# Issuing the unmasked attention score products twice in a fused layer kernel

**Profile.** The page is one execution under the profiler, slowest core; times in us unless marked ns, Lnnn a source line. Parts: engine busy times, 40 slices in busy tenths (PEclk is TensorE's granted clock), DMA queues, the critical chain, the costliest instruction groups (busy, mean ns, idle before and its releaser), DMA issues.

```text
span 534.3 us, 6781 instructions; the slowest of 8 cores (526.9 to 534.3 us)
## 1 busy us (share of the span) xinstructions
PE 423.0 (79%) x2280; PEld 202.7 (38%) x2315; DVE 213.4 (40%) x302; ACT 213.9 (40%) x399; POOL 84.8 (16%) x78
## 2 busy tenths in 40 slices
PE   0311799568866778787985699999999899999994
PEld 0311644413322433333443264444444344444441
DVE  0310474953492492761663554444344011111111
ACT  3800558424775857852664443333333011111111
POOL 0420042864615113030001000100000000000000
PEclk9955799969956855855998799999999999999998
DMA  7999999200199983727691950099970222211110
GB/s 195 284 159 174 172 184 169 80 1 1 20 161 163 202 205 69 120 50 218 110 297 47 168 107 2 0 156 163 168 145 1 80 79 80 77 71 68 66 74 39
DMA packets 13953, 61.76 MB, mean 116 GB/s; under 512 B 2368, under 2 KB 4960, under 8 KB 9312
## 3 DMA queue, kind: packets, MB, share of 16 engines
q0 software_dynamic: 5728, 35.88, 40.6%
q1 hardware_dynamic: 8192, 25.45, 14.1%
HBM read 87.75 MB, written 9.45 MB: 182 GB/s over the span
## 4 chain that ended last, share of the span: by engine, by line
PE 65%; DVE 10%; DMA 9%; issue 7%; ACT 4%; POOL 4%; SPq 0%; DVEq 0%; ACTq 0%; POOLq 0%
PE ps L510 21%; PE ps L525 21%; PE ps L319 8%; DMA XB<-mod_w_p 6%; PE ps L388 4%; DMA RF<-x_p 3%; PE ps L355 3%; PE ps L370 2%; PE ps L400 2%; POOL XA L903 1%; PE ps L347 1%; DVE XB L770 1%; PE ps L275 1%; PE ps L314 1%; DVE XA L854 1%
## 5 line engine op out<-in xcount | busy, mean ns | idle before, releaser
L525 PE MATMUL ps<-XB,XA 128*128 128x512 bf16 x501 | 110.1, 380 | 2.5 <-DVE XA L871 1.9
L525 PEld LDWEIGHTS ps<-XB,XA 128*128 128x128 bf16 x512 | 50.0, 98 | 62.6 <-issue 2.4
L871 DVE TENSOR_TENSOR XA<-STG 128x512 bf16<-128x512 f32 x64 | 44.1, 692 | 65.3 <-ACT STG L667 65.3
L667 ACT ACTIVATE STG<-ps 128x512 f32<-128x512 f32 x64 | 38.2, 597 | 75.8 <-PE ps L510 73.8
L355 PE MATMUL ps<-XA,XB 64*128 64x512 bf16 x76 | 38.6, 515 | 23.1 <-ACT XB L534 13.2
L510 PE MATMUL ps<-RC,RD 128*128 128x512 bf16 x252 | 55.4, 380 | 0.2
L319 PE MATMUL ps<-RC,XA 128*128 128x512 bf16 x203 | 49.4, 398 | 2.0 <-DVE RC L808 1.4
L677 ACT ACTIVATE STG<-ps 128x1024 bf16<-128x1024 f32 x8 | 8.2, 1023 | 100.0 <-PE ps L525 100.0
L881 DVE SCALAR_TENSOR_TENSOR STG<-ps,stat,RF 128x1024 f32<-128x1024 f32 x8 | 10.3, 1284 | 94.7 <-ACT stat L681 94.7
L510 PEld LDWEIGHTS ps<-RC,RD 128*128 128x128 bf16 x256 | 25.0, 98 | 30.2
L510 PE MATMUL ps<-RC,XA 128*128 128x512 bf16 x125 | 29.8, 396 | 6.6 <-DVE RC L787 6.3
(11 more groups left out here) (159 smaller groups left out, 546.5 us busy)
## 6 DMA issues: line engine op xcount, KB each, us to landing
XB<-w_down_p POOLq DMA_DIRECT2D x8, 1024.0 KB, 22.1
XA<-mod_w_p POOLq DMA_DIRECT2D x7, 1024.0 KB, 12.3
XB<-mod_w_p POOLq DMA_DIRECT2D x4, 1024.0 KB, 21.1
RD<-w_up_p POOLq DMA_DIRECT2D x4, 1024.0 KB, 16.8
STG<-x_scratch SPq DMA_DIRECT2D x8, 512.0 KB, 3.2
y<-STG SPq DMA_DIRECT2D x8, 512.0 KB, 2.6
STG<-x_p SPq DMA_DIRECT2D x1, 2048.0 KB, 11.0
RF<-x_p SPq DMA_DIRECT2D x1, 2048.0 KB, 16.8
```

The source lines that it names most:

```text
L525: ins = pe.matmul(PS[t % 4][:, hf * 512:(hf + 1) * 512], lhsT=actT[:, c, t * 128:(t + 1) * 128], rhs=wdn[:, c, hf * 512:(hf + 1) * 512], s ...
L667: act.activation(out=RL[n % 4], in_=bank(n % 4 if n < 12 else n % 8), func=AF.Relu).then_inc(f_relu, 1)
L871: dve.tensor_tensor(out=actT[:, c, th * 512:th * 512 + 512], in0=rl, in1=rl, op=ALU.mult).then_inc(f_act, 1)
```

**Starting point.**

| what | value |
|---|---|
| time, median of 3 runs (lowest to highest) | 534.73 us (533.93 to 535.28) |
| the profiled execution: its time, its span | 535.83 us, 534.3 us |
| TensorE busy, share of the span | 423.0 us, 79% |
| VectorE, ScalarE busy | 213.4 us, 213.9 us |
| mean granted clock, share of full speed | 0.872 |
| score products (L355) | 76 matmuls, 38.6 us busy, from 111.3 to 242.0 us |
| mask products (L358) | 28 matmuls, 14.2 us busy |
| P·V products (L370) | 304 matmuls, 29.7 us busy |

**Task.**

```python
def one_block(args):
    qi, i = args
    ...
    s_loc = jnp.einsum('bqkgd,bskd->bkgqs', qi, kl).astype(jnp.float32) * scale
    s_loc = jnp.where(valid, s_loc, NEG_INF)
    s_ctx = jnp.einsum('bqkgd,bskd->bkgqs', qi, k_ctx).astype(jnp.float32) * scale
    logits = jnp.concatenate([s_loc, s_ctx, sink_logits(sink, s_loc.shape)], axis=-1)
    p = jax.nn.softmax(logits, axis=-1)
    ...
```

**Change tried.** For a unit without mask (slot is None), the score matmul is issued once more ahead of itself, with the same operands, into the same bank. Both start a new accumulation, so the second overwrites what the first wrote. Only the second one signals ScalarE.

```diff
             if k >= 3:
                 pe.wait_ge(p_ok, k - 2)
             out = bank(k % 3).rearrange("p (c n) -> p c n", c=4)
+            if slot is None:
+
+                pe.matmul(out, lhsT=kT[g * 64:(g + 1) * 64, col:col + 128], rhs=qT[g * 64:(g + 1) * 64, :, i * 128:(i + 1) * 128], start=True, stop=True)
             ins = pe.matmul(out, lhsT=kT[g * 64:(g + 1) * 64, col:col + 128], rhs=qT[g * 64:(g + 1) * 64, :, i * 128:(i + 1) * 128], start=True, stop=slot is None)
```

**Outcome.** Run time went up by 1.5%.

The kernel with the change takes 543.0 us (median of 4 runs, 541.3 to 544.34) against 534.73 us before: a ratio of 1.0154, 95% interval 1.0115 to 1.0193, so 8.3 us slower. The profiled execution after took 541.3 us, the quickest of its four, and the profiled one before 535.83 us, slower than the four timed ones; so these two traces are only 5.5 us apart in time and in span.

The account below looks back on a forecast made before the run. No single engine bounds the stretch from 108 to 249 us, a chain of waits that changes engine; 48 copies at about 0.43 us make about 21 us, of which 39%, about 8 us, reaches the end: 542 us, range 534 to 550.

Parts of the forecast that it names:

- The time of a copy: Attention stage: each added score product holds TensorE 0.31 us at full clock, 0.54 at half; about 21 us for 48.
- half-clock time, 76 of 141 us: Attention stage: clock at half in 150 to 169, 182 to 217 and 227 to 249 us; mean copy about 0.43 us.
- The share that reaches the end: Attention chain: copies lie on it as often as score products do now, 39% of 21 us, about 8 us.
- The strongest way to the other side: Attention stage: copies fill TensorE's gaps, keeping 2.4 GHz; minus 15 plus 5, about 525 us; chance of faster 0.20.
- partial gain: Attention stage: extra 64-row score products look unlikely to lift the clock, but might do so in part; no size given.

**Why the prediction was right.**

The change adds a second, overwriting score product ahead of 48 of the 76 real ones. The prediction said 542 us, within 534 to 550, with 0.72 for slower; the measured time is 543.0 us. **The main cause is that TensorE has about 16.5 us more work in the attention stage, nearly half of which reaches the stage's end, and that on the slowest cores this work does not lift its clock.** On cores whose mean clock is nearly unchanged (0.70 before, 0.69 after) the stage grows from about 137.3 to 144.9 us; the stages behind it keep their length (285.3 and 284.6 us).

- *The time of a copy.* The prediction took 0.31 us at full clock and 0.54 us at half clock, about 21 us for 48. That was too much: it read the distance from a score product to the mask product, which runs over 128 rows. In front of a product on the same 64 rows a copy holds TensorE 0.22 and 0.40 us, and TensorE's busy time grew by about 16.5 us. Cutting the copies to a quarter of their columns, with all else kept, brought them to 0.08 us at half clock and the kernel from 1.0154 to 1.0032 times the time before. The prediction's half-clock time, 76 of 141 us, also leaves out some 6 us at the stage's start (111.3 to 117.5 us at 0.50), which changes its mean by little.
- *The share that reaches the end.* The prediction took the share that the score products already had on the chain, 39%. Measured is about 45% (7.5 of 16.5 us); TensorE's waits inside the stage took up 9.6 us. The two errors, a copy too long and a share too small, nearly cancel: 8 us predicted, 8.3 measured, and that it came so close is luck. After the change the score products and their copies hold 37.8 us of the chain against 15.2, far more than the stage grew; so the earlier share was near what reached the end, but no run shows that it sets it. The share is not a constant of the kernel, either: with a third product in each place the next 17 us of work lengthened the stage by 13.4 us, as only 3.8 us of it fell into TensorE's idle time where 9.4 us of the first set had, and the kernel took 556.82 us.
- *That the signal's delay is not a cost of its own.* The prediction did not separate this. With the copies taken over all 128 rows and put behind the signal instead of in front (all but 7 of them), the time is 1.0034 times that before, against 1.0031 in front; at a clock of 0.77 the stage takes 138.1 to 139.2 us behind and 138.4 us in front. So the place does not matter there; TensorE's time does. For copies over 64 rows this was not tried.
- *The strongest way to the other side: the copies keep TensorE at 2.4 GHz, about 525 us.* It did not come, as the prediction had argued: half-row score products did not lift the clock before the change, and more of them did not either. After the change TensorE was busy for 20.00 of 20 us between 230 and 250 us on the slowest core at a granted clock of 0.50 throughout, and with three products in each place the stage's clock was 0.69. The prediction left room for a partial gain, and six of eight cores had one: their stage has 0.72 or 0.73, where one of eight had that before, and takes 142.0 to 143.2 us, about 2 us less than the two at 0.69. The spread of the times goes with the clock too: in the runs of 544.3 us the slowest cores have a whole-run clock of 0.864 or 0.865 and spans of 542.7 us, in those of 541.3 and 541.75 us 0.870 and about 540 us.
- *How near that other side was.* With the same number of copies and columns over 128 rows instead of 64, seven of eight cores showed 0.77 to 0.79 in the stage, and the kernel was 1.0031 times the time before in place of 1.0154. The one core that stayed at 0.71 took 145.8 us for a stage that others did in 135.5. The two quickest of its runs, without such a core, took 533.29 and 533.87 us, the median of all 538.14; so it is at best even with the kernel without copies (535.26 us beside it).

What is open: whether rows as such, or something that goes with them, decides the clock; and why one core with the same instructions kept the low clock. Rows alone do not settle it: on that core TensorE was busy for 20.00 of 20 us at 0.50 (230 to 250 us) with copies over 128 rows as well.

**What to carry to other kernels.**

Work added to an engine that often waits is not free even where that engine is busy three quarters of a stage: read how long one instruction holds the engine from start to next start in front of the very neighbour that it gets, and take its present share of the chain as a first estimate of what reaches the end. It is a rough guide (39% against 45% here), and what reaches the end rises as the idle time fills: of a second set of copies 13.4 of 17.2 us did. If matmuls are added to keep the clock up, look in the trace at what ran just before the clock rose, and try filler of that shape; filler that does not move the clock is pure cost, and here even the filler that moved it on most cores gained no time.

**What the runs showed of the hardware.**

- TensorE can be busy without a gap and stay at 1.2 GHz: 20.00 of 20 us at a granted clock of 0.50, with score products over 64 rows and their copies, masks, P·V and short transposes. In the kernel before, the three rises from 150 us on (about 169, 216 and 254 us) came in or shortly behind runs of 128-row matmuls of 512 columns: eight from 164.4 us, seven on record from 211.5 us, and those of the output projection from 249.0 us. With 128-row copies it rose on one core in the middle of score products, at 235.2 us, and on another stayed at 1.2 GHz from 230 to 250 us. The Trainium skill, TensorE: Matmul & The Clock Gate, Part 1, says that the gate has the two levels 1.2 and 2.4 GHz and goes by how busy TensorE has been of late. The levels agree with these rows; busy time alone does not tell them apart, and here the measurement decides.
- Cores that run the same instructions in the same execution can keep different clocks, and it counts: 0.71 against 0.79 over the stage was 145.8 against 135.5 us.
- A matmul's hold on TensorE depends on what follows: at half clock a score product over 64 rows takes 0.40 us to the next start before a product on the same rows and 0.54 us before one on all 128. A mask product over 128 rows takes 0.40 us before one on 128 rows with other weights, and 0.54 us before one on 64. So a change of rows costs about 0.14 us at that clock, and a change of weights alone shows no cost.
